# Seven-product feed-forward of a two-layer decoder kernel: partial sums taken in place in PSUM, products reordered

### Which function is being tuned?

```python
def decoder_layer(x, ...):
    ...
    x = layer_norm(DEEPNORM_ALPHA * x + mix, ln1_g, ln1_b)
    hid = jnp.square(jax.nn.relu(jnp.einsum('bld,df->blf', x, w_up)))
    x = layer_norm(DEEPNORM_ALPHA * x + jnp.einsum('blf,fd->bld', hid, w_down), ln2_g, ln2_b)
    return x, kv_rows, conv_new, h_new
```

### What does the change do?

- The hidden block before its split (`h_raw`, three corners) moves from four SBUF slots to one slot in three of the four PSUM banks `px`. The fourth corner `b12` stays in SBUF. ScalarE squares it in PSUM, and the turned operands and the remainder are formed by VectorE from PSUM.
- The products of up and down quads go in the order 1, 6, 5, 7, 4, 2, 3 instead of 1, 6, 5, 4, 2, 7, 3. The copy of product 5 by ScalarE is gone; VectorE reads it in its bank. In down quads the copy of product 1 is gone too: VectorE adds and subtracts the bank itself.
- A first quad uses the four banks like the others (three products were in `px` before) and runs 1, 6, 4 and 5 ahead as far as the last hidden block allows, five products before.
- The weight blocks are laid out in another order, and GpSimd makes the remainders in five pieces, the last two of them 1024 wide, instead of four. Two operand remainders of x that GpSimd made at the start of the part go to VectorE.
- The VectorE program of a quad is reordered: the work on the previous hidden block is put between the steps of the present quad.

The diff, cut to its core:

```diff
-ORDER = {"head": (1, 3, 2, 5, 7, 6, 4), "up": (1, 6, 5, 4, 2, 7, 3), "down": (1, 6, 5, 4, 2, 7, 3),
-         "first": (1, 2, 3, 4, 5, 6, 7)}
-BLOCK = {1: 0, 2: 1, 3: 6, 4: 3, 5: 2, 6: 4, 7: 5}
+ORDER = {"head": (1, 3, 6, 5, 7, 4, 2), "up": (1, 6, 5, 7, 4, 2, 3), "down": (1, 6, 5, 7, 4, 2, 3),
+         "first": (1, 6, 4, 5, 7, 2, 3)}
+BLOCK = {1: 0, 5: 1, 2: 2, 4: 3, 6: 4, 7: 5, 3: 6}
...
+        h_raw = px[:, :].rearrange("p (a b) -> p a b", a=4)[:, 0:3, 0:HT]
...
+            def late_products(L, n, rhs, step=None):
+
+                need_block(L, n, 7)
+                pe.wait_ge(q_dve, dve_took(L, n, 1))
+                product(n, 7, bank["X"], rhs, start=False).then_inc(q_done, 1)
+                if KINDS[n] != "first":
+                    need_block(L, n, 4)
+                    bank_taken(L, n - 1, "W")
+                    product(n, 4, bank["W"], rhs).then_inc(q_done, 1)
+                if step is not None:
+                    step(0)
+                need_block(L, n, 2)
+                pe.wait_ge(q_dve, dve_took(L, n, 2 if KINDS[n] == "up" else 3))
+                product(n, 2, bank["Z"], rhs, start=False).then_inc(q_done, 1)
+                if step is not None:
+                    step(1)
+                need_block(L, n, 3)
+                pe.wait_ge(q_dve, dve_took(L, n, 3 if KINDS[n] == "up" else 4))
+                product(n, 3, bank["Y"], rhs, start=False).then_inc(q_done, 1)
+
+            def quad(L, n, rhs, step=None):
+
+                for p, name in ((1, "Z"), (6, "X"), (5, "Y")):
                     need_block(L, n, p)
                     bank_taken(L, n - 1, name)
-                    product(n, p, outs[p], h_operand, range(3))
-                pe.wait_ge(hid_split, 32 * L + 2 * (4 * q + 3) + 1)
-                for p in (1, 2, 3):
-                    product(n, p, outs[p], h_operand, (3,)).then_inc(q_done, 1)
-                pe.wait_ge(hid_split, 32 * L + 2 * (4 * q + 3) + 2)
-                for p in (4, 5):
-                    product(n, p, outs[p], h_operand, (3,)).then_inc(q_done, 1)
-                for p, name in ((6, "W"), (7, "Y")):
+                    product(n, p, bank[name], rhs).then_inc(q_done, 1)
+                late_products(L, n, rhs, step)
+
+            def first_quad(L, n, q):
+
+                early = ((1, "Z"), (6, "X"), (4, "W"), (5, "Y"))
+                pe.wait_ge(hid_split, 32 * L + 2 * (4 * q + 2) + 2)
+                for p, name in early:
                     need_block(L, n, p)
                     bank_taken(L, n - 1, name)
-                    product(n, p, outs[p], h_operand).then_inc(q_done, 1)
+                    product(n, p, bank[name], h_operand, range(3))
+                for i, (p, name) in enumerate(early):
+                    pe.wait_ge(hid_split, 32 * L + 2 * (4 * q + 3) + (1 if i == 0 else 2))
+                    product(n, p, bank[name], h_operand, (3,)).then_inc(q_done, 1)
+                late_products(L, n, h_operand)
...
-                nc.scalar.activation(h_raw[i][:, 1:3, :], h_raw[i][:, 1:3, :], ACT.Relu, scale=-1.0)
+                nc.scalar.activation(h_raw[:, 1:3, :], h_raw[:, 1:3, :], ACT.Relu, scale=-1.0)
                 act.drain()
-                nc.scalar.activation(h_raw[i], h_raw[i], ACT.Square).then_inc(hid_sq, 1)
+                nc.scalar.activation(h_raw, h_raw, ACT.Square)
                 act.drain()
-                nc.scalar.activation(h_hi[i], h_raw[i], ACT.Copy).then_inc(hid_hi, 1)
+                nc.scalar.activation(h_hi[j % 4], h_raw, ACT.Copy).then_inc(hid_hi, 1)
...
+            def plain_corner(L, n, prev):
 
                 act.wait_ge(q_done, product_done(L, n, 2))
-                src = spare[0] if n == 0 else bank["Z"]
-                nc.scalar.activation(h_raw[j % 4][:, 0, :], src, ACT.Relu).then_inc(q_act, 1)
+                if prev is not None:
+                    act.wait_ge(hid_split, 32 * L + 2 * prev + 1)
+                nc.scalar.activation(h_raw[:, 0, :], bank["Z"], ACT.Relu).then_inc(q_act, 1)
...
+            def turns(L, j):
+
+                t = t_raw[j % 4]
+                dve.wait_ge(hid_hi, 16 * L + j + 1)
                 dve.drain()
-
-            def turn_one(L, j):
-                i = j % 4
-                dve.wait_ge(hid_sq, 16 * L + j + 1)
-                nc.vector.tensor_tensor(t_raw[i][:, 0:2, :], h_raw[i][:, 0:2, :],
+                nc.vector.tensor_tensor(t[:, 0:2, :], h_raw[:, 0:2, :],
                                         b12.unsqueeze(1).to_broadcast([P, 2, HT]), ALU.subtract)
-
-            def turn_two(L, j):
-                i = j % 4
                 dve.drain()
-                nc.vector.scalar_tensor_tensor(t_raw[i][:, 2, :], t_raw[i][:, 0, :], -1.0, h_raw[i][:, 1, :],
-                                               ALU.mult, ALU.subtract)
-
-            def turn_three(L, j):
-                i = j % 4
+                nc.vector.scalar_tensor_tensor(t[:, 2, :], t[:, 0, :], -1.0, h_raw[:, 1, :], ALU.mult, ALU.subtract)
                 dve.drain()
-                nc.vector.scalar_tensor_tensor(t_raw[i][:, 3, :], t_raw[i][:, 2, :], -1.0, h_raw[i][:, 2, :],
-                                               ALU.mult, ALU.subtract).then_inc(hid_turned, 1)
+                nc.vector.scalar_tensor_tensor(t[:, 3, :], t[:, 2, :], -1.0, h_raw[:, 2, :], ALU.mult, ALU.subtract)\
+                  .then_inc(hid_turned, 1)
 
             def hidden_low(L, j):
-                i = j % 4
-                dve.drain()
-                dve.wait_ge(hid_hi, 16 * L + j + 1)
-                nc.vector.tensor_tensor(h_lo[i], h_raw[i], h_hi[i].bitcast(F32), ALU.subtract).then_inc(hid_split, 1)
+                nc.vector.tensor_tensor(h_lo[j % 4], h_raw, h_hi[j % 4].bitcast(F32), ALU.subtract).then_inc(hid_split, 1)
 
             def turns_low(L, j):
-                i = j % 4
                 dve.wait_ge(hid_thi, 16 * L + j + 1)
-                nc.vector.tensor_tensor(t_lo[i], t_raw[i], t_hi[i].bitcast(F32), ALU.subtract).then_inc(hid_split, 1)
+                nc.vector.tensor_tensor(t_lo[j % 4], t_raw[j % 4], t_hi[j % 4].bitcast(F32), ALU.subtract).then_inc(hid_split, 1)
...
+            def corner22(L, n):
                 dve.drain()
-                if n == 0:
-                    nc.vector.tensor_tensor(h_raw[i][:, 1, :], u3, bank["Y"], ALU.add).then_inc(q_dve, 1)
-                else:
-                    dve.wait_ge(q_act, act_took(L, n, 2))
-                    nc.vector.tensor_tensor(h_raw[i][:, 1, :], u3, p5s, ALU.add).then_inc(q_dve, 1)
+                dve.wait_ge(q_done, product_done(L, n, 5))
+                nc.vector.tensor_tensor(h_raw[:, 1, :], u3, bank["Y"], ALU.add).then_inc(q_dve, 1)
+
+            def corner21(L, n):
                 dve.wait_ge(q_done, product_done(L, n, 4))
-                nc.vector.tensor_tensor(h_raw[i][:, 2, :], u3, bank["W"], ALU.add).then_inc(q_dve, 1)
+                nc.vector.tensor_tensor(h_raw[:, 2, :], u3, bank["W"], ALU.add).then_inc(q_dve, 1)
...
-            def down_early(L, n, q, p):
-
-                m1, m2, fresh = 2 * p, 2 * p + 1, q == 0
-                dve.wait_ge(q_act, act_took(L, n, 1))
-                into(quarter(m1, 1), p1s, ALU.add, fresh).then_inc(q_dve, 1)
-                into(halves(part[:, m2, :]), pair_of(p1s), ALU.subtract, fresh).then_inc(q_dve, 1)
...
+            def down_six(L, n, q, p):
+                dve.wait_ge(q_done, product_done(L, n, 6))
+                into(quarter(2 * p, 1), bank["X"], ALU.add, q == 0).then_inc(q_dve, 1)
+
+            def down_one(L, n, q, p):
                 dve.drain()
-                dve.wait_ge(q_done, product_done(L, n, 6))
-                into(quarter(m1, 1), bank["X"], ALU.add).then_inc(q_dve, 1)
+                into(quarter(2 * p, 1), bank["Z"], ALU.add).then_inc(q_dve, 1)
+                into(halves(part[:, 2 * p + 1, :]), pair_of(bank["Z"]), ALU.subtract, q == 0).then_inc(q_dve, 1)
...
+            def up_slot(L, n):
+
+                prev = quad_of(n - 1)[1] if KINDS[n - 1] in ("up", "head") else None
                 if KINDS[n - 1] == "down":
                     down_last(L, n - 1, quad_of(n - 1)[2])
-                    sums(L, n + 1)
-                    row_one(L, n)
-                    row_two(L, n, j)
-                    return
+                elif KINDS[n - 1] == "up":
+                    corner12(L, n - 1)
+                if prev is not None:
+                    square12()
+                sums_one(L, n + 1)
+                sums_two(L, n + 1)
+                row_one(L, n)
+                sums_three(L, n + 1)
+                if prev is not None:
+                    turns(L, prev)
+                row_two(L, n)
+                if prev is not None:
+                    hidden_low(L, prev)
+                corner22(L, n)
+                corner21(L, n)
+                if prev is not None:
+                    turns_low(L, prev)
+
+            def first_slot(L, n, q):
+
+                j = 4 * q + 3
```

(208 more changed lines are left out.)

151 lines of the change are left out of this document (48 added, 103 removed).

### What does the profiler show before the change?

One profiled execution on the slowest core, in us unless ns is written; L12 is line 12 of the kernel. 1 busy time (PEld: TensorE's weight loads), 2 busy tenths in 40 slices (PEclk: granted clock), 3 DMA queues, 4 the chain that ended last, 5 costly groups with the idle time before them and its releaser, 6 DMA issues.

```text
span 2813.1 us, 51306 instructions
## 1 busy us (share of the span) xinstructions
PE 2523.7 (90%) x20664; PEld 2380.9 (85%) x20664; DVE 1826.9 (65%) x2619; ACT 1368.2 (49%) x1936; POOL 1029.9 (37%) x701
## 2 busy tenths in 40 slices
PE   7979999999999777878799899999999997878876
PEld 7957999999999777878789579999999997878776
DVE  4353677776216888898853437777751278898887
ACT  3252767767332534344342436776763325343343
POOL 4313111111113666656653031111111145756664
PEclk9999999999999889989899999999999998989888
DMA  4225576776773121212122256777677721212211
GB/s 142 81 104 204 147 198 173 199 191 178 175 167 106 50 68 64 91 64 87 61 90 78 93 212 167 187 194 197 176 190 166 170 93 46 77 63 87 76 61 62
DMA packets 96487, 353.91 MB, mean 126 GB/s; under 512 B 11792, under 2 KB 11856, under 8 KB 89856
## 3 DMA queue, kind: packets, MB, share of 16 engines
q0 software_dynamic: 36064, 167.93, 24.1%
q1 hardware_dynamic: 60192, 182.74, 19.5%
HBM read 321.55 MB, written 29.07 MB: 125 GB/s over the span
## 4 chain that ended last, share of the span: by engine, by line
PE 56%; DVE 25%; ACT 6%; DVEq 5%; issue 3%; DMA 2%; ACTq 1%; POOL 1%; POOLq 1%; SPq 0%
PE acc L543 12%; PE acc L544 11%; PE acc L546 11%; PE acc L661 2%; PE acc L664 2%; PE acc L663 2%; DVE region L1770 2%; DVEq L1654 2%; PE px L993 2%; DVE region L2081 1%; DVE region L1716 1%; DVE region L1710 1%; PE px L1005 1%; DVE wring L1704 1%; DVE region L2193 1%
## 5 line engine op out<-in xcount | busy, mean ns | idle before, releaser
L543 PE MATMUL acc<-xhi,whi 128*128 128x272 f32 x2592 | 728.4, 299 | 2.6 <-issue 2.4
L544 PE MATMUL acc<-xlo_parts,whi 128*128 128x272 f32 x2592 | 699.0, 289 | 0.0
L546 PE MATMUL acc<-xhi,wring_parts 128*128 128x272 f32 x2592 | 537.4, 288 | 0.0
L543 PEld LDWEIGHTS acc<-xhi,whi 128*128 128x128 f32 x2592 | 488.2, 188 | 23.6 <-issue 20.5
L544 PEld LDWEIGHTS acc<-xlo_parts,whi 128*128 128x128 f32 x2592 | 488.5, 188 | 2.8
L546 PEld LDWEIGHTS acc<-xhi,wring_parts 128*128 128x128 f32 x2592 | 405.4, 188 | 0.0
L1141 ACT ACTIVATE whi<-wring 128x1024 fp32r<-128x1024 f32 x216 | 227.3, 1053 | 353.6 <-DMA wring<-in_wst 316.9
L2332 POOL DMA_DIRECT2D wring_parts<-in_wst x142 | 123.7, 900 | 629.7 <-ACT wring_parts L1144 553.6
L2354 POOL TENSOR_TENSOR wring_parts<-wring,whi 128x1024 fp32r<-128x1024 f32 (+1 forms) x120 | 270.1, 2276 | 190.6 <-DVE wring L1665 124.1
L2354 POOL TENSOR_TENSOR big_parts<-big,big_parts 128x1024 fp32r<-128x1024 f32 (+1 forms) x128 | 291.2, 2302 | 131.7 <-DVE big L1665 101.4
L2325 POOL TENSOR_TENSOR wring_parts<-wring,whi 128x1024 fp32r<-128x1024 f32 x74 | 181.3, 2455 | 254.8 <-ACT whi L1141 245.1
(11 more groups left out here) (367 smaller groups left out, 6332.2 us busy)
## 6 DMA issues: line engine op xcount, KB each, us to landing
wring<-in_wst SPq DMA_DIRECT2D x246, 512.0 KB, 3.7
wring_parts<-in_wst POOLq DMA_DIRECT2D x142, 512.0 KB, 6.5
region<-scratch_ac POOLq DMA_DIRECT2D x16, 1088.0 KB, 7.6
region<-in_st POOLq DMA_DIRECT2D x16, 1024.0 KB, 6.1
out_stout<-region POOLq DMA_DIRECT2D x16, 1024.0 KB, 7.4
big<-in_wst SPq DMA_DIRECT2D x64, 256.0 KB, 2.9
big<-in_wst SPq DMA_DIRECT2D x32, 512.0 KB, 3.4
wring<-in_wst SPq DMA_DIRECT2D x60, 256.0 KB, 2.8
```

The source lines that it names most:

```text
L543: nc.tensor.matmul(o, w_hi_, hi, start=first, stop=False)
L544: nc.tensor.matmul(o, w_hi_, lo, start=False, stop=False)
L546: mm = nc.tensor.matmul(out[:, 512 * h:512 * h + HT], w_lo_, parts(h)[0], start=False, stop=last)
```

### How fast was the old version?

| what | value |
|---|---|
| median of three runs | 2825.72 us |
| profiled execution, its time | 2814.89 us |
| profiled execution, its span | 2813.1 us |
| mean granted TensorE clock | 0.953 of full |
| TensorE matmuls busy | 2523.7 us, 90% |
| VectorE busy | 1826.9 us, 65% |
| ScalarE busy | 1368.2 us, 49% |
| GpSimd busy | 1029.9 us, 37% |
| chain that ended last: TensorE / VectorE / ScalarE | 56% / 25% / 6% |

### Did it help?

Faster: a run takes 3.1% less time than it did.

The kernel after the change takes 2735.7 us (median of four runs, 2733.3 to 2741.76 us), against 2825.09 us before: a ratio of 0.9686 with a 95% interval of 0.9668 to 0.9705, 89.4 us less. The profiled execution after took 2741.76 us with a span of 2740.0 us; the mean granted TensorE clock rose from 0.953 to 0.969 of full.

A forecast was written before the change was run, and what follows sets the result against it. The prediction took VectorE to bound the feed-forward up quads; savings of 77 (ups), 17 (downs), 50 (firsts) and about 10 us (the rest) made 154 us, 160 with a higher clock, giving 2665 us, range 2600 to 2740 us.

The forecast's parts named there:

- TensorE has slack, VectorE bounds the up quads: Feed-forward part: an up quad recurs every 15.8 us, mostly on VectorE, while TensorE's 84 matmuls need 10.6 us.
- The turning steps fall to 0.7 and about 0.4 us: Two VectorE steps turning a hidden block, 2.71 and 2.46 us, fall to those times as their sources move to PSUM.
- Up quads go from 15.8 to 12.3 us, 77 us in 22: Up quads with a block to turn lose 4 to 5 us of VectorE work; 3.5 us saved in each of 22.
- First quads save 50 us because the turning work before them gets shorter: Eight first quads each wait 10.1 us for the block just before them; shorter turning work leaves about 4 us.
- Down quads save 17 us: The 24 down quads lose the slow subtraction and gain at most 0.7 us each.
- The remaining quads save 10 us: The remaining up quads and the head quads together give about 10 us.
- The way to the other side, TensorE waiting for GpSimd because product 7 comes earlier: Product 7's remainder, made last, delays every quad; downs 14 us, ups 15.8, near 2850 us; chance of slower 0.04.
- The clock, about 6 us: A higher clock where TensorE waits less adds a few us, taking the saving from 154 to 160 us.

### Why was the prediction right in sign and off in size?

The forecast was 2665 us, from a sum of 154 us saved plus about 6 for the clock, with a range up to 2740 us; 89.4 us were saved and 2735.7 us lies just inside.

The main cause of the outcome: a VectorE step with both inputs in SBUF is held up while a GpSimd instruction runs (2.71 us for a turning step, against 0.74 us with GpSimd nearly idle), and the change takes such steps out of GpSimd's way. It does so mostly by moving one of their inputs to PSUM: with the hidden block put back into SBUF and the rest of the change kept, the kernel took 2809.81 us, so 76 of the 89.4 us come only with the move, and 13 with the rest. With GpSimd nearly idle in both, the kernel before took 2609.35 us and the kernel after 2618.91 us: nothing is gained where there is no such wait.

- **TensorE has slack, VectorE bounds the up quads: right.** With GpSimd nearly idle an up quad took 10.7 us, as the forecast took from the matmuls (10.6 us).
- **The turning steps fall to 0.7 and about 0.4 us: right.** They went from 2.71 and 2.46 us to 0.72 and 0.44 us. The forecast did not say why they were slow, and so not what would become of the wait.
- **Up quads go from 15.8 to 12.3 us, 77 us in 22: this step failed.** They saved 28.9 us. 15.8 us was the pace of one stretch where the mean of all 22 was 14.8 us, which makes 23 us of the miss. The other 25 us are the 12.3 us, which took the steps that stay in SBUF at about their old cost, while the wait for GpSimd moved on to them: the squaring went from a median of 1.53 to 2.12 us, the remainder of the turned operands from 1.29 us to a mean of 3.0 us. A quad ended at 13.5 us. With GpSimd nearly idle these two took 0.44 and 1.29 us, an up quad 10.7 us and the kernel 2618.91 us, so this waiting is where the missing gain is.
- **First quads save 50 us because the turning work before them gets shorter: too little for them alone, too much with what follows, and by another way.** Their wait of 10 us went, and they saved 74.4 us. But the move to PSUM did not do that: with the hidden block back in SBUF they took 100.0 us in all, against 189.5 before and 115.1 after the change. The new order did, in which VectorE turns the block before it forms the weight sums that start GpSimd. Then VectorE is behind when they end, the clock falls, and the down quad after each went from 11.2 to 15.7 us, 35.9 us in eight. Together 38.5 us.
- **Down quads save 17 us: wrong.** The 24 lost 20.7 us, since those eight inherit the lag; the other 16 saved 15.2 us.
- **The remaining quads save 10 us: right in the sum, by luck.** The heads took 17.0 us less and the ups behind a down 7.0 us more; the forecast names neither.
- **The way to the other side, TensorE waiting for GpSimd because product 7 comes earlier: did not happen.** TensorE waited 2.6 us in all for GpSimd before and not at all after.
- **The clock, about 6 us: of the right sign, its worth open.** It rose by 0.016 of full in the mean of the profiled execution, and from 0.90 and 0.89 to 0.94 and 0.96 in the two feed-forward parts. No run changes the clock alone.

With GpSimd nearly idle the changed kernel takes 117 us less (2735.7 to 2618.91 us); that is what the same cause still costs it, with the lower clock that goes with the waits. For the kernel before it was 214 us (2823.24 to 2609.35). With GpSimd nearly idle the two kernels' feed-forward parts take the same time within 2.4 us: the change avoids the contention and takes away next to nothing else.

### What carries over to other kernels?

Where a VectorE instruction with two SBUF inputs shows several times the duration of the same shape with one input in PSUM, look at what GpSimd runs at that moment before counting operations; moving one input to PSUM brings its plain duration back. So does working the step at a moment when GpSimd has nothing to do, as the new order did for the first quads. Then ask which SBUF-only steps remain, since GpSimd's work is as long as before and the next such step in the queue takes the wait over. A saving that is worked out for one engine's step should also be carried through the next stage, where the engine's lag may come back.

### What did the runs show of the hardware that was not expected?

The wait is not a slowing by share. In the chain of the kernel after, the remainder of the turned operands (line 1696) starts at 1169.53 and ends at 1172.79 us, and the squaring (line 1676) starts at 1173.23 and ends at 1175.34 us, while GpSimd's five instructions run back to back:

```profile
1165.48 9.57 POOL L2301 TENSOR_TENSOR wring_parts<-wring,whi 128x512 fp32r<-128x512 f32 x5 [3.52 <-DVE wring L1642]
```

The last two of the five by themselves:

```profile
1169.27 2.38 POOL L2301 TENSOR_TENSOR wring_parts<-wring,whi 128x1024 fp32r<-128x1024 f32 x1
1171.60 3.44 POOL L2301 TENSOR_TENSOR wring_parts<-wring,whi 128x1024 fp32r<-128x1024 f32 x1
```

The engines took turns. The remainder began while the first of these two ran, and ended 1.14 us after it had ended (1171.65 us), little less than the 1.29 us it takes alone. The second GpSimd instruction, of the same shape as the first, took 3.44 us instead of 2.38 us. The squaring began while that one ran, and ended 0.29 us behind it (1175.05 us). The seven steps with an input in PSUM that start between 1165.49 and 1168.95 us ran at 0.43 to 1.00 us through the same GpSimd work.

Halving the length of GpSimd's instructions took the squaring from 2.2 to 0.9 us. The Trainium skill, "SBUF — State Buffer", section "SBUF: two separate sides", says of the port pair shared by the two engines that it is "an exclusive lock, not a bandwidth split", held for a whole instruction, and section "Who interferes with whom" says that a VectorE instruction with at most one SBUF input, outside the modes that use two ports, does not meet it. The traces agree: 0.72 us with one input in PSUM, 2.71 us with both in SBUF, 0.74 us with both in SBUF and GpSimd nearly idle.

The wait goes both ways, as the 3.44 us show. In the same way GpSimd's pieces of 512 took 1.30 us in the mean after the change and 1.44 us where all its pieces were that short and more VectorE steps came between them.
